# A two-layer diffusion backbone: masks with a place of their own, tap-time weights in four transfers, and LayerNorm's chunk pairs in two steps

## The edit

The masks move to a stretch of the arena that nothing else uses until the convolution, and their load moves from the step `("sec", "C")` to the step `("preph",)`, ahead of the other loads and stores there. A weight piece whose load stands between 12 steps before the first tap of a token set and its last tap (`IN_PARTS`) is loaded by four transfers of two eighths each; users still wait for the event of the fourth. The LayerNorm step of a chunk pair becomes two: `nsub` subtracts the mean at the old position, `nrm` multiplies 0.9 * r2 positions later, and the steps of other work that fall between stand between them on VectorE.

```diff
@@ norm
-    plan += [(end + 3 + p * 2 * r2, ("nrm", key, p)) for p in range(4)]
+    plan += [x for p in range(4) for x in ((end + 3 + p * 2 * r2, ("nsub", key, p)), (end + 3 + p * 2 * r2 + 0.9 * r2, ("nrm", key, p)))]
@@ after place_pieces
+TAPS = [[n for n, x in enumerate(STEPS) if x[:2] == ("tap", s)] for s in range(2)]
+IN_PARTS = {x[1] for n, x in enumerate(STEPS) if x[0] == "load" and any(taps[0] - 12 <= n <= taps[-1] for taps in TAPS)}
@@ build_program
-    MASKS = view(X0 + 47616, [4, 128], BF16)
+    MASKS = view(X0 + 64000, [4, 128], BF16)
@@ dve_program
-            elif kind == "nrm":
+            elif kind == "nsub":
                 _, key, p = step
-                tw = width(key)
-                mean, rstd = ps[:, banks.of(("ln1", key)), 0:tw], RSTD[KEY_NO[key] % 2][:, 0:tw]
+                mean = ps[:, banks.of(("ln1", key)), 0:width(key)]
                 q.wait_ge(ln_rstd, key)
                 for c in (2 * p, 2 * p + 1):
                     z = z_of(key, c)
                     dve.tensor_tensor(z, z, mean, ALU.subtract).then_inc(*ln_sub.on(key + (c,)))
+
+            elif kind == "nrm":
+                _, key, p = step
+                rstd = RSTD[KEY_NO[key] % 2][:, 0:width(key)]
                 for c in (2 * p, 2 * p + 1):
                     z = z_of(key, c)
                     q.wait_ge(ln_sub, key + (c,))
@@ pool_program
-                pool.dma_start(out=RING[SLOT[p]], in_=W[PIDX[p.split(".")[0]]]).then_inc(*w_in[SLOT[p]].on(p, 16))
+                src = W[PIDX[p.split(".")[0]]]
+                if p in IN_PARTS:
+
+                    for c in range(0, 6, 2):
+                        pool.dma_start(out=RING[SLOT[p]][:, c:c + 2, :], in_=src[:, c:c + 2, :]).then_inc(*w_in[SLOT[p]].on((p, c), 16))
+                    pool.dma_start(out=RING[SLOT[p]][:, 6:8, :], in_=src[:, 6:8, :]).then_inc(*w_in[SLOT[p]].on(p, 16))
+                else:
+                    pool.dma_start(out=RING[SLOT[p]], in_=src).then_inc(*w_in[SLOT[p]].on(p, 16))
...
-            elif step == ("sec", "C"):
-                q.wait_ge(pv_mm, ("pv", 0, len(KEYS[0]) - 1))
-                pool.dma_start(out=MASKS, in_=masks_d).then_inc(*mask_in.on("masks", 16))
 
             elif kind == "preph":
                 q.wait_ge(prep_h, (1, "qkv", 2, 7))
+                pool.dma_start(out=MASKS, in_=masks_d).then_inc(*mask_in.on("masks", 16))
                 pool.dma_start(out=KC, in_=kctx_d).then_inc(*kc_in.on("kc", 16))
                 pool.dma_start(out=VC, in_=vctx_d).then_inc(*vc_in.on("vc", 16))
```

## The program it belongs to

```python
# layer 0, latent tokens: 128-token blocks see +-128 tokens and all context keys
s_loc = jnp.where(mask, s_loc, NEG_INF)          # in_window & in_range
p = softmax(concat([s_loc, s_ctx, sink]))
# layer 1: pointwise GLU, depthwise conv of width 31, LayerNorm, SiLU, pointwise
u = a * sigmoid(gte)
u = conv_depthwise(u, dw_w) + dw_b               # 31 taps
u = silu(layer_norm(u, cn_g, cn_b)) @ pw2_w + pw2_b
# after every sub-layer
x = layer_norm(ALPHA * x + gate * sub_out, g, b) # over 1024 channels
# MLP
square(relu(h @ w1 + b1)) @ w2 + b2              # 1024 -> 4096 -> 1024
```

## Baseline

| | |
|---|---|
| median of 3 runs | 1637.91 us (1635.86 to 1639.95) |
| profiled execution | 1641.02 us |
| span of its slowest core | 1639.3 us |
| spans of the eight cores | 1623.5 to 1639.3 us |
| mean granted TensorE clock of the cores | 0.979 to 0.985 |
| TensorE matmuls busy | 1498.5 us, 91% |
| ScalarE busy | 779.3 us, 48% |
| VectorE busy | 701.1 us, 43% |
| GpSimd busy | 323.1 us, 20% |
| weight loads (`RING<-W`) | 111 issues, 9.8 us median to landing |

### Profiler output for the unedited kernel

The page is one execution under the profiler, slowest core; times in us unless marked ns, Lnnn a source line. Parts: engine busy times, 40 slices in busy tenths (PEclk is TensorE's granted clock), DMA queues, the critical chain, the costliest instruction groups (busy, mean ns, idle before and its releaser), DMA issues.

```text
span 1639.3 us, 32728 instructions; the slowest of 8 cores (1623.5 to 1639.3 us)
## 1 busy us (share of the span) xinstructions
PE 1498.5 (91%) x12268; PEld 739.1 (45%) x12268; DVE 701.1 (43%) x1257; ACT 779.3 (48%) x1281; POOL 323.1 (20%) x389
## 2 busy tenths in 40 slices
PE   1899888899999998999988999999998999999995
PEld 0444332333335545546555545465444444344444
DVE  0246644644544854420323448521142348522227
ACT  0646347646451648025070646723334356842347
POOL 1045613100001535000101026400010115200011
PEclk9999988999999999999999999999999999999998
DMA  9977721068527339724224433325233444454402
GB/s 177 274 161 135 115 44 27 1 115 142 89 45 180 65 66 150 134 52 79 54 53 79 78 59 71 61 43 103 55 56 76 78 78 76 103 131 77 78 1 103
DMA packets 23735, 146.03 MB, mean 89 GB/s; under 512 B 2464, under 2 KB 5024, under 8 KB 8096
## 3 DMA queue, kind: packets, MB, share of 16 engines
q0 software_dynamic: 16848, 120.99, 41.0%
q1 hardware_dynamic: 6736, 22.97, 4.2%
HBM read 250.25 MB, written 10.49 MB: 159 GB/s over the span
## 4 chain that ended last, share of the span: by engine, by line
PE 73%; ACT 8%; issue 7%; DMA 6%; DVE 4%; POOL 2%; ACTq 0%; DVEq 0%; POOLq 0%; SPq 0%
PE ps L677 31%; PE ps L687 21%; PE ps L711 7%; PE ps L733 4%; DMA RING<-W 3%; ACT ps L803 2%; PE ps L701 2%; PE ps L658 2%; PE ps L633 2%; PE ps L614 1%; PE ps L660 1%; DMA ARENA<-masks 1%; PE ps L699 1%; ACT HS L752 1%; ACT HP L846 1%
## 5 line engine op out<-in xcount | busy, mean ns | idle before, releaser
L677 PE MATMUL ps<-ARENA,RING 128*128 128x512 bf16 (+2 forms) x2368 | 478.1, 355 | 9.7 <-issue 5.6
L677 PEld LDWEIGHTS ps<-ARENA,RING 128*128 128x128 bf16 x2368 | 226.9, 98 | 231.5 <-issue 29.8
L1083 POOL DMA_DIRECT2D RING<-W x111 | 61.5, 555 | 971.6 <-PE ps L677 336.3
L687 PE MATMUL ps<-HS,RING 128*128 128x352 bf16 (+1 forms) x1280 | 236.0, 340 | 8.2 <-ACT ARENA L805 7.7
L687 PE MATMUL ps<-HP,RING 128*128 128x512 bf16 x1024 | 237.0, 381 | 4.0 <-DVE ARENA L989 2.2
L803 ACT ACTIVATE ps<-ps,VEC 128x512 f32<-128x512 f32 (+1 forms) x224 | 134.5, 601 | 185.6 <-PE ps L687 183.0
L1008 DVE SCALAR_TENSOR_TENSOR ARENA<-ps,COEF,ARENA 128x352 f32<-128x352 f32 (+2 forms) x208 | 128.8, 631 | 218.8 <-PE ps L677 218.7
L1008 DVE SCALAR_TENSOR_TENSOR RP<-ps,COEF,RP 128x512 f32<-128x512 f32 x160 | 119.2, 749 | 159.3 <-PE ps L677 159.0
L687 PEld LDWEIGHTS ps<-HS,RING 128*128 128x128 bf16 x1280 | 123.4, 98 | 113.9 <-issue 15.2
L779 ACT ACTIVATE ARENA<-ps 128x1024 bf16<-128x1024 f32 (+1 forms) x132 | 119.8, 908 | 105.4 <-PE ps L633 104.9
L813 ACT ACTIVATE ARENA<-ARENA 128x512 bf16<-128x512 f32 (+2 forms) x120 | 62.4, 540 | 199.3 <-PE ps L701 151.0
(11 more groups left out here) (108 smaller groups left out, 1604.0 us busy)
## 6 DMA issues: line engine op xcount, KB each, us to landing
RING<-W POOLq DMA_DIRECT2D x111, 1024.0 KB, 9.8
ARENA<-xT SPq DMA_DIRECT2D x3, 1408.0 KB, 15.4
ARENA<-xS SPq DMA_DIRECT2D x1, 4224.0 KB, 19.5
yP<-RP SPq DMA_DIRECT2D x8, 512.0 KB, 7.8
RP<-xP SPq DMA_DIRECT2D x1, 2048.0 KB, 16.9
RP<-xP POOLq DMA_DIRECT2D x1, 2048.0 KB, 47.3
ARENA<-xH SPq DMA_DIRECT2D x1, 2048.0 KB, 24.7
yS<-ARENA SPq DMA_DIRECT2D x4, 512.0 KB, 2.7
```

What stands on the lines that cost most here:

```text
L677: i = pe.matmul(ps[:, b, 0:tw], slot[:, kc, m % 4 * 128:(m % 4 + 1) * 128], src[:, kc, c0:c0 + tw], start=kc == 0, stop=kc == 7)
L687: i = pe.matmul(ps[:, b, 0:tw], slot[:, kc, m % 4 * 128:(m % 4 + 1) * 128], H[s][:, kc, a0:a0 + tw], start=kc == 0, stop=kc == 7)
```

## On the chip

New time over old: 0.9908, so faster.

The changed kernel takes 1624.1 us (median of four) against 1638.93 us (median of four) in the same comparison: ratio 0.9908, 95% interval 0.9883 to 0.9933. That is 15.1 us less, 11.0 to 19.2 us by the interval.

The account below looks back on a forecast made before the run. The prediction took TensorE, busy for 91% of the span, to bound the kernel nearly everywhere. Masks 12.7 us plus four-part weights 4 minus split normalisation 2 gave about 14 us less, so 1624 us, range 1615 to 1633.

Parts of the forecast that it names:

- priced them at 12.7 us: Masks before the output projection: loaded about 100 us earlier they are there in time, giving 11.0 + 1.7 = 12.7 us.
- as forecast: Attention behind the masks' wait: it has no other late transfer, so most of the 12.7 us should stay.
- I charge 2 us: Split normalisation: removes no work, delays the chunks that ScalarE already awaits for 10.3 and 7.6 us; 2 us of loss.
- about a quarter, 4 us: Four-part weights around the taps: can only help unexplained TensorE waits of 11.0 and 5.6 us; gain 4 us.
- The guess about the cause: TensorE's unexplained waits, 11.0 us before the taps and 5.6 us before one linear matmul: instructions arriving behind a long transfer.
- The strongest way to slower: 23 normalisations each hold TensorE up by one more 0.75 us accumulation: 17 us, ending at 1642 us; chance of slower 0.04.
- the large term: Masks loaded early, before the output projection: 12.7 us gained.
- The two small ones: Four-part weights around the taps, 4 us gained, and the split normalisation, 2 us lost.

## Looking back

### Why the prediction was right, and what cancelled in it

**The main cause: the masks arrive in time.** In the kernel before, the masks' transfer was issued only when the context attention had left their memory, right behind two weight transfers of 1024 KB, and took 16.46 us to land, where the same 128 KB took 5.2 us when they were issued early. VectorE waited 13.4 us for them, its program in order held the output projection's results behind that wait, and TensorE stood still for 11.0 us. With the masks' new place and early load alone the kernel took 12.4 us less (ratio 0.9924, 0.9899 to 0.9949), most of the whole gain of 15.1 us (0.9908). The prediction priced them at 12.7 us: 11.0 us of wait and 1.7 us for a slow group of matmuls after it. Measured in the attention stretch: 13.0 us less, of which 10.7 are TensorE's idle time. The rest is its busy time: in the 29 us after the projections on one core the mean granted clock was 0.76 before, 0.94 with the masks alone and 1.00 in the changed kernel. Nothing behind took the gain back, as forecast: with the masks alone no engine waits for a transfer from 215 to 490 us on the slowest core.

**The step that failed first: "I charge 2 us" for the split normalisation.** It gained 6.7 us alone (0.9959, 0.9935 to 0.9982). The prediction reasoned that the multiplication comes later and that ScalarE, which waits for it, would wait longer; what TensorE itself waits for it put at nothing. ScalarE's waits did grow, from 10.2 to 12.3 us and from 7.6 to 8.1 us in the two groups of chunks that it awaits most. But TensorE's own waits for VectorE fell (means of the cores): for the last subtraction of a normalisation, which frees the PSUM bank of its mean, from 5.0 to 3.4 us, and for the end of an attention block, which frees the bank of its second products, from 6.2 to 5.2 us. The end of the kernel after the last matmul got 0.7 us shorter. In all TensorE's idle time fell by 3.7 us over the three stretches with normalisations outside the taps, and those stretches shrank by 7.2 us; the other half is busy time, part of it a higher granted clock, and is not fully explained. The accumulations that now pass between subtraction and multiplication are not what TensorE stood behind: its waits for them stayed at about 0.5 us once the masks were early. A wait that pointed to the gain, TensorE's own of 2.9 us before the statistics, was in the same view of the kernel before.

**The step that failed next: "about a quarter, 4 us" for the four transfers.** Alone they cost 3.8 us (1.0023, 1.0009 to 1.0038). The guess about the cause held: TensorE's waits for nothing that the profile shows are caused by the weight transfers, and what is late is instructions. With only a quarter of these weights brought in, the waits before the taps fell from 8.8 to 0.4 us (means of the cores) and the tap stretches by 15.1 us. In the kernel before, all 40 such waits of 0.8 us or more around the taps end 1.2 to 1.6 us after a packet of 16 KB on the instruction queue landed. What failed is that cutting a transfer helps. The same 36.7 MB went through the same queue in 11086 packets instead of 5040, back to back, and the waits stayed at 7.9 us, where runs with whole transfers had 8.0 to 9.8. The Trainium skill, "Runtime: NRT & Kernel Launch", section "Instruction fetch mechanics", says that instructions are refilled in blocks of 16 KiB through a DMA queue of their own while the current ones run, and that the cost is mostly hidden. The trace agrees with the block (53 packets and 0.87 MB on the instruction queue in the 550 us that hold the taps, about 16 KB each); with weight transfers beside it the cost isn't hidden here, and the measurement decides. Where exactly the 3.8 us are lost stays open; TensorE's wait for GpSimd's sums of chunk pairs grew from 6.4 to 6.9 us with the transfers alone and from 8.2 to 10.6 us together with the split, which is part of it at most.

**The strongest way to slower,** one more accumulation of 0.75 us on TensorE's path in each of 23 normalisations, didn't come about: with the split alone TensorE's waits for accumulations were 11.0 us in the attention stretch against 11.2 before (means of the cores), and the kernel got faster.

**The total.** The sum was 12.7 + 4 - 2 = 14.7, taken as about 14 us, and 15.1 us were measured. The parts measured alone give 12.4 - 3.8 + 6.7 = 15.3 us. So the large term was right in its mechanism and size. The two small ones both had the wrong sign, and that they came to 2 us together in the forecast and to 2.9 us when measured is luck. Without the four transfers the kernel gained 17.5 us (0.9893, 0.9849 to 0.9937).

### What to carry to other kernels

A small transfer can hold a large kernel when it has to wait for memory that another stage still uses, stands behind large transfers in its queue, and an in-order engine needs it first: look in the chain of waits for a transfer that takes long for its size (here 16.46 us for 128 KB) and give its data a place of their own. When one engine runs long pairs of operations, ask which of its consumers stands on the path: here an earlier subtraction, which frees a bank for TensorE, was worth more than the delay of the multiplication that ScalarE waits for. Cutting a transfer into pieces that follow each other at once leaves the queue as full as before. If another stream suffers from it, fewer bytes at that time help, as the run with a quarter of the weights shows; moving the bytes to another time was not tried.

### What the runs showed of the hardware that was not expected

TensorE's stalls in the tap stretches, up to 5.62 us long, depend on the weight transfers there, though no matmul waits for those weights: 8.8 us per core before the taps with 36.7 MB on the weight queue, 0.4 us with 26.7 MB. Each of the 40 stalls of 0.8 us or more ends 1.2 to 1.6 us after a block of instructions landed. The spread of the first tap stretch among the cores goes from 312 to 321 us down to 309 to 310 us. So most of the scatter among the cores of one run goes with this traffic. And a wait of TensorE cost more than its length here: of 13.0 us that the early masks gave back in the attention stretch, 2.3 were busy time, while the median granted clock of that stretch rose from 0.950 to 0.965.
